# A transformer-layer kernel on eight cores: one of four split buffers given up for two more raw weight slots

## The chip, the cores and the metric

The kernel runs on the 8 cores of one Trainium2 chip. Each core has a matrix engine (TensorE, PE in the profile), a vector engine (VectorE, DVE), a scalar engine (ScalarE, ACT), a general engine (GpSimd, POOL) and an engine that here only issues transfers (SyncE, SP); 16 DMA engines per core move data between device memory and the core's on-chip memory. Each engine works through its own instruction list in order, and waits on semaphores for the others. The metric is the device time in microseconds (us) of the slowest core.

## What is computed

One encoder layer for 256 frames of a new stream and 8 running streams of 16 frames, with d_model 2048, all in float32. Cut to what matters:

```python
def reference(x_prompt, x_sample, ...):
    xp, xs = layer_norm(x_prompt, ...), layer_norm(x_sample, ...)
    mp, st_p = mixer(xp, ..., no cache)            # 8 attention heads + 8 gated-DeltaNet heads,
    ms, st_s = mixer(xs, ..., cache, state)        # one shared input projection w_in, one w_out
    xp, xs = (layer_norm(ALPHA * x + m, ...) for x, m in ((xp, mp), (xs, ms)))
    xp, xs = (layer_norm(ALPHA * x + swiglu(x, w_gate, w_up, w_down), ...) for x in (xp, xs))
    return xp, xs, keys, values, logf, states, conv tails

def swiglu(x, w_gate, w_up, w_down):
    return (jax.nn.silu(x @ w_gate) * (x @ w_up)) @ w_down
```

All weights pass through every core once. A core makes the keys and values of its head for all rows it needs (256 + 16), and everything else for 48 rows of its own.

## The kernel before

**Pieces.** The weights are cut into 408 pieces of 128 x 1024 float32 (512 KB), which every core streams through in one fixed order (ORDER, PIECE_OF): 0 to 47 are 24 key/value tiles of two pieces each, 48 to 63 two blocks of queries, 64 to 79 eight more key/value tiles, 80 to 111 four blocks (queries and gate), 112 to 143 the four blocks of w_out (eight pieces each), then comes the LayerNorm, 144 to 319 the 22 gate and up blocks of the feed-forward, 320 to 407 the four blocks of w_down with 22 pieces each, then the last LayerNorm.

**What one piece goes through.** SP transfers it from device memory into a slot (weights_sp, line 511). ScalarE writes its rounded high part into w_hi (split_act, line 395), VectorE the remainder into w_lo (split_dve, line 402), and TensorE multiplies with both: kv_piece (line 424) with 24 matmuls of 128 x 272 per piece, own_piece (line 455) with 4 matmuls of 128 x 512. There are SPLIT = 4 pairs of w_hi and w_lo; piece g uses pair g % SPLIT, so split_act waits until piece g - SPLIT has been multiplied (w_used). In the loop over g, ScalarE and VectorE first split piece g + SPLIT and then do their other steps of g; TensorE multiplies piece g and then does its steps. The other steps are, by stage: in the key/value tiles a convolution and the pieces of a triangular solve (tick), then attention, and per block an evacuation on ScalarE (line 474), a fold on TensorE (line 480) and a residual or an activation on VectorE (lines 1487, 1510).

**Slots.** choose_transfers lays out at build time which transfer brings which pieces into which slots. RING = 3 slots ("raw") are there for the whole kernel. 22 others are parts of tiles whose first use is over ("over_xs", "region_..." and so on); each opens at a fixed piece (OPEN_AT: 6 at piece 86, which is 7 past the last key/value piece, 3 at 95, 6 at 106, 5 at 126, 2 at 135), and five of them close again. From piece 95 on the slots listed in PAIRED are filled two at a time by one transfer of 1 MB. The planner always takes the unit whose content is oldest. SP issues the transfers in that order and, before each, waits until the slot's last piece has been split (w_split, which VectorE counts), and before a slot's first use until the data that lay there is no longer needed (slot_free). So a transfer that waits holds up all that are behind it.

**Entry.** Before the main loop, entry_act and entry_dve normalise and split the input in four quarters, and each quarter's loop turn also splits one weight piece (lines 684 and 669).

Of the kernel before, what the change touches and what calls it, by code (L numbers as in the profile page):

```python
# [53 lines left out]
PW = UNITS * P  # L54
CW = 512

RING = 3
SPLIT = 4
GK, GV, FKT, FVT, KV_TILES = (H * n for n in range(5))
HALF = 64  # L60
PQ = HALF + NQ
# [18 lines left out]
HST_SLOTS = 5  # L80


OPEN_AT = [0] * RING + [XS_FREE] * (HST_SLOTS + 1) + [XS_FREE + 9] * 3 + [LAST_PIECE[B_FQ + 1] + 11] * 6 + [LAST_PIECE[B_OUT - 1] + 15] * 5 + \
    [LAST_PIECE[B_OUT - 1] + 24] * 2
CLOSED_AT = [LAST_PIECE[B_FFN + 1 + 4 * (n - RING)] - 9 if RING <= n < RING + HST_SLOTS else PIECES for n in range(len(OPEN_AT))]


PAIRS_FROM = XS_FREE + 9
PAIRED = [(0, 1)] + [(RING + n, RING + n + 1) for n in (0, 2)] + [(RING + HST_SLOTS + n, RING + HST_SLOTS + n + 1) for n in (4, 6, 10, 12, 15)]


def choose_transfers():

    last, transfers, g = [-1] * len(OPEN_AT), [], 0
    while g < PIECES:
        paired = {n: pair for pair in PAIRED for n in pair} if g >= PAIRS_FROM else {}
        units = [paired.get(n, (n,)) for n in range(len(OPEN_AT)) if n == paired.get(n, (n,))[0]]
# [12 lines left out]
LOADS = [sum(1 for first, unit, _ in TRANSFERS if first <= g and unit[0] == QUEUE_OF[g]) for g in range(PIECES)]  # L110
LAST_IN_HST = [max(g for g in range(PIECES) if SLOT[g] == RING + n) for n in range(HST_SLOTS)]
TURN_LAG = 2
# [89 lines left out]
def encoder_layer(nc, d):  # L202
# [3 lines left out]
    def sem(name):  # L206
        if name not in sems:
            sems[name] = top.enter_context(nc.semaphore(name))
        return sems[name]

    def sb(name, shape):
        return top.enter_context(nc.sbuf_tensor(name, shape, F32))

    with top:

        raw = sb("raw", [P, RING, PW])
        w_hi, w_lo = (top.enter_context(nc.sbuf_tensor(n, [P, SPLIT, PW], F32R)) for n in ("w_hi", "w_lo"))
        xs_at = nc.sbuf_base
# [23 lines left out]
        def carve(region, at, *shape):  # L242
# [97 lines left out]
        past_mst = (KF + KD) * 2 * HALF  # L340
        homes = [(raw[:].rearrange("p n c -> p (n c)"), n * PW) for n in range(RING)] + [(over_xs[:], n * PW) for n in range(HST_SLOTS)] + \
            [(over_xs[:], past_mst), (of_vcb, 0), (region_vm[:], 0), (region_z[:], H * P)] + \
# [20 lines left out]
        def dve_link(dve, ins):  # L363

            chain["dve"] += 1
            ins.then_inc(sem("dve_chain"), 1)
            dve.wait_ge(sem("dve_chain"), chain["dve"])
# [20 lines left out]
        def split_act(act, g):  # L388

            if g >= PIECES:  # L390
                return
            act.wait_ge(sem(f"w_loaded{QUEUE_OF[g]}"), 16 * LOADS[g])
            if g >= SPLIT:
                act.wait_ge(sem("w_used"), g - SPLIT + 1)
            nc.scalar.activation(w_hi[:, g % SPLIT, :], slots[SLOT[g]], ACT.Copy).then_inc(sem("w_high"), 1)  # L395

        def split_dve(dve, g):

            if g >= PIECES:
                return  # L400
            dve.wait_ge(sem("w_high"), g + 1)
            nc.vector.tensor_tensor(w_lo[:, g % SPLIT, :], slots[SLOT[g]], w_hi[:, g % SPLIT, :], ALU.subtract)\  # L402
                .then_inc(sem("w_split"), 1)
# [9 lines left out]
        def kv_piece(pe, g):  # L413
# [5 lines left out]
            for u in range(UNITS):  # L419
# [3 lines left out]
                for j, (w, x) in enumerate(((w_hi, xs_hi), (w_hi, xs_lo), (w_lo, xs_hi))):  # L423
                    last = nc.tensor.matmul(bank[tile % 2][:, 0:KV], w[:, g % SPLIT, c], x[:, k, :],  # L424
                                            start=(k == 0 and j == 0), stop=(k == KD - 1 and j == 2))
# [214 lines left out]
        def row_rsqrt(dve, t):  # L640

            n = ROWS[t]
            y, x, tmp = (row_rstd[0:n, t, j:j + 1] for j in range(3))
            dve_link(dve, nc.vector.tensor_scalar(x, row_mean[0:n, t, 1:2], 1e-5, None, ALU.add))
            rsqrt(dve, y, x, tmp)

        def entry_dve(dve):
            V = nc.vector
            V.memset(cv, 0.0)
            for t in X_ORDER:  # L650
                n = ROWS[t]
                dve.wait_ge(sem(f"x_in{t}"), 16)
                for j in range(4):
                    last = V.bn_stats(row_stats[0:n, t, j, :], x_rows[t][:, j * CW:(j + 1) * CW])  # L654
                dve_link(dve, last)
                dve_link(dve, V.bn_aggr(row_mean[0:n, t, :], row_stats[0:n, t].rearrange("p j s -> p (j s)")))
                row_rsqrt(dve, t)
                V.tensor_scalar(x_rows[t], x_rows[t], row_mean[0:n, t, 0:1], row_rstd[0:n, t, 0:1], ALU.subtract, ALU.mult)\
                    .then_inc(sem("rows_scaled"), 1)
            dve.wait_ge(sem("vecs_in"), 16)  # L660
            for q in range(4):
                for k in (4 * q + 1, 4 * q + 3):
                    dve.wait_ge(sem("rows_turned"), k + 1)
                    V.tensor_scalar(xn[:, k, :], bank[2 + k % ENTRY_BANKS][:, 0:NT], vecs[:, 0, k:k + 1], vecs[:, 1, k:k + 1],
                                    ALU.mult, ALU.add).then_inc(sem("xn_ready_dve"), 1)
                k = slice(4 * q, 4 * q + 4)
                dve.wait_ge(sem("x_high"), q + 1)
                V.tensor_tensor(xs_lo[:, k, :], xn[:, k, 0:KV], xs_hi[:, k, :], ALU.subtract).then_inc(sem("xs_ready"), 1)
                split_dve(dve, q)
            dve.wait_ge(sem("wgs_high"), 1)  # L670
            V.tensor_tensor(wgs[:, :, 24:48], wg, wgs[:, :, 0:24], ALU.subtract).then_inc(sem("wgs_ready"), 1)

        def entry_act(act):
            act.wait_ge(sem("vecs_in"), 16)
            for q in range(4):
                for k in (4 * q, 4 * q + 2):
                    act.wait_ge(sem("rows_turned"), k + 1)
                    nc.scalar.activation(xn[:, k, :], bank[2 + k % ENTRY_BANKS][:, 0:NT], ACT.Identity,
                                         scale=vecs[:, 0, k:k + 1], bias=vecs[:, 1, k:k + 1]).then_inc(sem("xn_ready_act"), 1)
                act.wait_ge(sem("xn_ready_act"), 2 * q + 2)  # L680
                act.wait_ge(sem("xn_ready_dve"), 2 * q + 2)
                k = slice(4 * q, 4 * q + 4)
                nc.scalar.activation(xs_hi[:, k, :], xn[:, k, 0:KV], ACT.Copy).then_inc(sem("x_high"), 1)
                split_act(act, q)
            act.wait_ge(sem("consts_in"), 16 * 2)
            nc.scalar.activation(wgs[:, :, 0:24], wg, ACT.Copy).then_inc(sem("wgs_high"), 1)

# [887 lines left out]
        with nc.Block() as block:  # L1575
# [71 lines left out]
            @block.scalar  # L1647
            def _(act):
                entry_act(act)
                steps = {T_SUMS: sums_act, T_V0: v0_act, T_V1B: v1b_act, T_STATE: state_act, T_GROW: grow_act}  # L1650
                own_steps = {G_SILU - 1: q_act, G_RMS: rms_act, G_OTURN + 1: mix_act,
# [48 lines left out]
            @block.vector  # L1700
            def _(dve):
                entry_dve(dve)
                steps = {T_SUMS: sums_dve, T_NORM: norms_dve, T_KS0: ks0_dve, T_V0: v0_dve, T_V1: v1_dve, T_GROW - 1: masked_dve,
                         T_GROW: grow_dve, T_SS: ss_dve}
# [131 lines left out]
```

## Time and profile before

| what | us |
|---|---|
| median of 3 runs (lowest, highest) | 889.64 (888.32, 891.05) |
| the profiled execution's own time | 889.59 |
| its span on core 6, the slowest | 887.8 |
| spans of the 8 cores | 881.0 to 887.8 |
| busy on core 6: TensorE, VectorE, ScalarE | 765.0, 679.8, 502.2 |

Shares of the whole span mix stages with different limits, so the kernel is read in windows. On core 6 the stages are: entry (until 67 us), key/value tiles and the first two blocks (67 to 347), the last blocks of projections with attention (347 to 437), output blocks (437 to 478), LayerNorm (478 to 490), feed-forward (490 to 868), and the end with the last LayerNorm (868 to 888). In a window, an engine whose busy time equals the window's width sets the pace there; a DMA share of 1.00 means that the transfers do. The chain of waits follows the work that ended last back from the end, and so tells which engine or transfer each moment hung on. In a timeline row, what stands in brackets is how long the engine stood idle before the instruction and who released it.

### The profile page before, as it was taken

The numbers are of one execution on the slowest core, as the hardware profiler recorded it, in microseconds if no ns is written. First come the engines' busy times: TensorE is split into PE (matmuls) and PEld (weight loads), VectorE is DVE, ScalarE is ACT, GpSimd is POOL, SyncE is SP. The second block draws the span as 40 slices with busy tenths as digits, with TensorE's granted clock in tenths as the row PEclk, the third lists the DMA queues.
The fourth block names the chain that finished last, engine by engine and source line by source line (L and its number), as shares of the span: only waits on it lengthen the run. The fifth ranks groups of instructions, "written<-read, shape, count | busy, mean of one in ns | idle before, by whom it ended". The sixth has DMA issues, their size and how long they took to land.

```text
span 887.8 us, 11214 instructions; the slowest of 8 cores (881.0 to 887.8 us)
## 1 busy us (share of the span) xinstructions
PE 765.0 (86%) x4226; PEld 616.0 (69%) x4226; DVE 679.8 (77%) x933; ACT 502.2 (57%) x694; POOL 37.3 (4%) x61
## 2 busy tenths in 40 slices
PE   0889999999998998989886999888888798787875
PEld 0579999999988997867665666655455565455543
DVE  6667788876895437574898999987788787777776
ACT  0545554442334345445675788876676676666662
POOL 1030010100000003200000000000000000000000
PEclk9989999999999999899898899999999998997998
DMA  8224544453554445997999999999999999999991
GB/s 261 90 92 143 177 147 142 136 183 110 190 159 138 140 144 169 329 326 272 307 336 347 311 337 347 321 342 346 325 344 342 326 344 340 325 347 341 330 354 45
DMA packets 48279, 224.27 MB, mean 253 GB/s; under 512 B 5725, under 2 KB 6525, under 8 KB 35629
## 3 DMA queue, kind: packets, MB, share of 16 engines
q1 hardware_dynamic: 46721, 218.51, 73.6%
q0 software_dynamic: 1504, 5.04, 1.8%
q8 instruction: 33, 0.54, 0.2%
q14 instruction: 21, 0.17, 0.1%
HBM read 219.78 MB, written 3.76 MB: 252 GB/s over the span
## 4 chain that ended last, share of the span: by engine, by line
PE 40%; DMA 32%; DVE 23%; ACT 4%; issue 2%; SPq 0%; ACTq 0%; DVEq 0%
PE bank L424 22%; DVE w_lo L402 15%; DMA region_ext<-in_w 11%; DMA region_vn<-in_w 9%; DMA region_x<-in_w 6%; PE bank L455 5%; ACT w_hi L395 3%; DMA raw<-in_w 3%; DMA over_xs<-in_w 2%; PE bank L622 2%; PE bank L990 1%; PE bank L1006 1%; DVE region_t L1017 1%; DVE region_x L1014 1%; DVE region_vn L654 1%
## 5 line engine op out<-in xcount | busy, mean ns | idle before, releaser
L402 DVE TENSOR_TENSOR w_lo<-raw,w_hi 128x1024 fp32r<-128x1024 f32 x134 | 161.6, 1225 | 98.4 <-ACT w_hi L395 97.9
L455 PE MATMUL bank<-w_hi,xst 128*128 128x512 f32 x448 | 199.3, 445 | 32.1 <-DVE w_lo L402 26.6
L395 ACT ACTIVATE w_hi<-raw 128x1024 fp32r<-128x1024 f32 x134 | 139.3, 1053 | 128.2 <-PE bank L424 68.6
L424 PE MATMUL bank<-xs,w_hi 128*128 128x272 f32 x1024 | 202.8, 297 | 0.6 <-ACT region_x L1565 0.6
L455 PE MATMUL bank<-w_lo,xst 128*128 128x512 f32 x448 | 183.6, 410 | 0.0
L424 PEld LDWEIGHTS bank<-xs,w_hi 128*128 128x128 f32 x1024 | 165.1, 193 | 1.5 <-ACT region_x L1565 0.8
L455 PEld LDWEIGHTS bank<-w_hi,xst 128*128 128x128 f32 x448 | 88.5, 198 | 91.9 <-DVE w_lo L402 60.6
L424 PE MATMUL bank<-xs,w_lo 128*128 128x272 f32 x512 | 150.2, 293 | 0.0
L455 PE MATMUL bank<-w_hi,xs 128*128 128x512 f32 x240 | 108.2, 451 | 23.4 <-DVE w_lo L402 21.4
L455 PE MATMUL bank<-w_lo,xs 128*128 128x512 f32 x240 | 100.3, 418 | 0.0
L424 PEld LDWEIGHTS bank<-xs,w_lo 128*128 128x128 f32 x512 | 98.5, 192 | 0.0
L455 PEld LDWEIGHTS bank<-w_lo,xst 128*128 128x128 f32 x448 | 88.9, 199 | 13.5
L455 PEld LDWEIGHTS bank<-w_hi,xs 128*128 128x128 f32 x240 | 48.7, 203 | 57.5 <-DVE w_lo L402 29.0
L402 DVE TENSOR_TENSOR w_lo<-region_ext,w_hi 128x1024 fp32r<-128x1024 f32 x56 | 66.2, 1221 | 10.4 <-ACT w_hi L395 10.0
L402 DVE TENSOR_TENSOR w_lo<-over_xs,w_hi 128x1024 fp32r<-128x1024 f32 x48 | 57.4, 1223 | 16.1 <-ACT w_hi L395 15.9
L395 ACT ACTIVATE w_hi<-region_ext 128x1024 fp32r<-128x1024 f32 x56 | 56.5, 1050 | 20.1 <-DMA region_ext<-in_w 17.9
L395 ACT ACTIVATE w_hi<-over_xs 128x1024 fp32r<-128x1024 f32 x48 | 49.2, 1052 | 22.2 <-DMA over_xs<-in_w 12.2
L455 PEld LDWEIGHTS bank<-w_lo,xs 128*128 128x128 f32 x240 | 49.0, 204 | 7.9
L402 DVE TENSOR_TENSOR w_lo<-region_t,w_hi 128x1024 fp32r<-128x1024 f32 x30 | 35.9, 1221 | 9.5 <-ACT w_hi L395 9.2
L480 PEld LDWEIGHTS bank<-cn,region_a 128*128 128x128 f32 x272 | 36.6, 199 | 7.7 <-ACT region_a L474 5.4
L402 DVE TENSOR_TENSOR w_lo<-region_vn,w_hi 128x1024 fp32r<-128x1024 f32 x28 | 33.5, 1221 | 9.5 <-ACT w_hi L395 9.1
L480 PE MATMUL bank<-cn,region_a 128*128 128x96 f32 x272 | 37.2, 282 | 2.2 <-ACT region_a L474 2.0
(353 smaller groups left out, 989.5 us busy)
## 6 DMA issues: line engine op xcount, KB each, us to landing
raw<-in_w SPq DMA_DIRECT2D x104, 512.0 KB, 4.2
region_ext<-in_w SPq DMA_DIRECT2D x28, 1024.0 KB, 23.8
over_xs<-in_w SPq DMA_DIRECT2D x30, 512.0 KB, 17.9
raw<-in_w SPq DMA_DIRECT2D x15, 1024.0 KB, 21.9
region_t<-in_w SPq DMA_DIRECT2D x15, 1024.0 KB, 22.8
region_vn<-in_w SPq DMA_DIRECT2D x14, 1024.0 KB, 26.0
region_x<-in_w SPq DMA_DIRECT2D x13, 1024.0 KB, 27.2
over_xs<-in_w SPq DMA_DIRECT2D x9, 1024.0 KB, 14.8
```

Of the source, the lines that this page charges most:

```text
L395: nc.scalar.activation(w_hi[:, g % SPLIT, :], slots[SLOT[g]], ACT.Copy).then_inc(sem("w_high"), 1)
L402: nc.vector.tensor_tensor(w_lo[:, g % SPLIT, :], slots[SLOT[g]], w_hi[:, g % SPLIT, :], ALU.subtract)\
L424: last = nc.tensor.matmul(bank[tile % 2][:, 0:KV], w[:, g % SPLIT, c], x[:, k, :], start=(k == 0 and j == 0), stop=(k == KD - 1 and j == 2))
L455: last = nc.tensor.matmul(bank[b % 2][:, :], rows[:, k, :], w[:, g % SPLIT, c], start=(k == 0 and w is w_hi), stop=(g == LAST_PIECE[b] and ...
L480: last = nc.tensor.matmul(bank[b % 2][:, i * 96:(i + 1) * 96], ev(b)[:, i * P:(i + 1) * P], const("fold"), start=True, stop=True)
L622: last = nc.tensor.transpose(bank[2 + k % ENTRY_BANKS][:, t * P:t * P + n], x_rows[t][:, k * P:(k + 1) * P], ident[0:n, 0:n])
L654: last = V.bn_stats(row_stats[0:n, t, j, :], x_rows[t][:, j * CW:(j + 1) * CW])
L990: last = nc.tensor.matmul(bank[2 + g][:, m * P:(m + 1) * P], a_tile(j), U[:, j, :], start=True, stop=True)
L1006: last = nc.tensor.matmul(bank[2 + g][:, m * P:(m + 1) * P], T[:, j, :], Z[:, j, :], start=True, stop=True)
L1014: ins = V.tensor_tensor(U[:, at, :], U[:, at, :], tiles(bank[2 + g][:, 0:m * P], m), ALU.subtract)
L1017: ins = V.transpose(T[:, at, :], U[:, at, :])
```

## The change

The ring of permanent raw slots grows from 3 to 5, and the pairs of split buffers shrink from 4 to 3. The two new slots, with numbers 2 and 3 of the ring in the pair, are filled by one 1 MB transfer from piece 95 on (PAIRED); slot 4 of the ring takes single pieces, as slot 2 did. The on-chip memory in use stays the same: two raw slots more, one w_hi and one w_lo less, all of 4 KB per partition. The entry's four turns split only the first three pieces; piece 3 is split by the main loop at g = 0.

```diff
-RING = 3
-SPLIT = 4
+RING = 5
+SPLIT = 3
...
-PAIRED = [(0, 1)] + [(RING + n, RING + n + 1) for n in (0, 2)] + [(RING + HST_SLOTS + n, RING + HST_SLOTS + n + 1) for n in (4, 6, 10, 12, 15)]
+PAIRED = [(0, 1), (2, 3)] + [(RING + n, RING + n + 1) for n in (0, 2)] + [(RING + HST_SLOTS + n, RING + HST_SLOTS + n + 1) for n in (4, 6, 10, 12, 15)]
...
-                split_dve(dve, q)
+                if q < SPLIT:
+                    split_dve(dve, q)
...
-                split_act(act, q)
+                if q < SPLIT:
+                    split_act(act, q)
```

Since RING and SPLIT enter everywhere, three other things move. choose_transfers lays out 27 slots in place of 25 and makes 310 transfers in place of 314. A split waits for the piece three before it rather than four. And the split that stands at the head of loop turn g is that of piece g + 3, with the turn's other steps behind it as they were.

On SP, from the key/value pieces to the opening of the slots at pieces 86, 95 and 106, the issues stood so (raw is the ring; 128x2048 is a pair):

```order
L511 DMA raw<-in_w 128x1024 x84
L511 DMA over_xs<-in_w 128x1024 x6
L511 DMA raw<-in_w 128x1024 x3
L511 DMA vcb<-in_w 128x1024
L511 DMA region_vm<-in_w 128x1024
L511 DMA region_z<-in_w 128x1024
L511 DMA over_xs<-in_w 128x2048 x2
L511 DMA over_xs<-in_w 128x1024 x2
L511 DMA raw<-in_w 128x1024
L511 DMA raw<-in_w 128x2048
```

And now:

```order
L511 DMA raw<-in_w 128x1024 x84
L511 DMA over_xs<-in_w 128x1024 x6
L511 DMA raw<-in_w 128x1024 x3
L511 DMA vcb<-in_w 128x1024
L511 DMA region_vm<-in_w 128x1024
L511 DMA region_z<-in_w 128x1024
L511 DMA raw<-in_w 128x1024
L511 DMA over_xs<-in_w 128x2048 x2
L511 DMA over_xs<-in_w 128x1024 x2
L511 DMA raw<-in_w 128x2048
```

The other slots open at the same place among the transfers; one single piece into the ring stands ahead of the pairs of over_xs, and further down a second pair into the ring is added to each round.

On VectorE, at the end of the entry, the fourth quarter was followed by a split (L402) and then the gate weights' remainder (xst<-dec,xst):

```order
L668 TENSOR_TENSOR xs<-region_x,xs 128x1088
L402 TENSOR_TENSOR w_lo<-raw,w_hi 128x1024
L671 TENSOR_TENSOR xst<-dec,xst 128x16x24
L402 TENSOR_TENSOR w_lo<-raw,w_hi 128x1024 x2
L819 TENSOR_SCALAR region_cv<-region_ext,cw 128x275
L821 SCALAR_TENSOR_TENSOR region_cv<-region_ext,cw,region_cv 128x275 x3
```

And now:

```order
L668 TENSOR_TENSOR xs<-region_x,xs 128x1088
L672 TENSOR_TENSOR xst<-dec,xst 128x16x24
L402 TENSOR_TENSOR w_lo<-raw,w_hi 128x1024 x2
L821 TENSOR_SCALAR region_cv<-region_ext,cw 128x275
L823 SCALAR_TENSOR_TENSOR region_cv<-region_ext,cw,region_cv 128x275 x3
```

The split of piece 3 moved behind the gate weights' remainder, and with it every later one: the two splits ahead of a convolution are of pieces one lower than before.

## Rows read from the trace of the kernel before

**Rows 1.** Windows of core 6: us, width, busy us (instructions) per engine, clock, DMA share, GB/s.

```profile
67.00:347.00 280.00, 275.69 (x2153) 267.62 (x2153) 203.03 (x348) 121.43 (x246) 10.52 (x21) 1.00 0.46 149
347.00:372.00 25.00, 20.33 (x121) 17.53 (x121) 16.49 (x26) 12.39 (x17) 10.71 (x14) 0.86 0.93 302
...
437.00:478.00 41.00, 36.51 (x167) 27.77 (x166) 38.74 (x40) 33.78 (x39) 1.91 (x2) 1.00 1.00 338
...
505.00:566.00 61.00, 57.60 (x253) 41.18 (x252) 60.79 (x64) 53.82 (x61) 0.00 (x0) 1.00 0.99 338
566.00:868.00 302.00, 250.47 (x939) 166.26 (x938) 242.95 (x232) 208.20 (x222) 2.86 (x3) 0.93 1.00 337
```

**Rows 2.** Chain that ended last, DMA stage: start us, us, what.

```profile
566.72 27.50 DMA region_x<-in_w
```

**Rows 3.** Windows around the two stretches with DMA idle, columns as above.

```profile
416.00:428.00 12.00, 11.28 (x63) 8.74 (x62) 5.90 (x8) 7.63 (x14) 0.00 (x0) 1.00 0.50 168
494.00:500.00 6.00, 6.00 (x24) 4.50 (x23) 5.16 (x5) 5.31 (x6) 0.00 (x0) 0.89 0.72 240
```

**Rows 4.** The chain in the key/value tiles, columns as in rows 2.

```profile
161.01 6.05 PE bank L424 x48
168.16 6.05 PE bank L424 x48
```

**Rows 5.** Timeline, VectorE, key/value tiles: start us, us, instruction, count, [idle before].

```profile
164.22 2.36 DVE L402 TENSOR_TENSOR w_lo<-raw,w_hi 128x1024 fp32r<-128x1024 f32 x2
...
172.18 2.35 DVE L402 TENSOR_TENSOR w_lo<-raw,w_hi 128x1024 fp32r<-128x1024 f32 x2
```

**Rows 6.** Timeline, all engines, 366 to 372 us.

```profile
367.96 1.23 DVE L402 TENSOR_TENSOR w_lo<-over_xs,w_hi 128x1024 fp32r<-128x1024 f32 x1 [0.80 <-ACT w_hi L395]
...
368.31 0.39 PE L455 MATMUL bank<-w_lo,xst 128*128 128x512 f32 x1
...
369.67 0.85 PE L1229 MATMUL bank<-region_t,region_vn 128*48 128x128 f32 x6 [0.98 <-DVE region_vn L1196]
```

**Rows 7.** The chain in the output blocks.

```profile
456.34 6.90 DVE w_lo L402 x6
...
466.27 6.90 DVE w_lo L402 x6
```

**Rows 8.** Timeline, all engines, one output block.

```profile
454.75 0.40 PE L455 MATMUL bank<-w_lo,xs 128*128 128x512 f32 x1
...
455.25 2.96 ACT L395 ACTIVATE w_hi<-region_ext 128x1024 fp32r<-128x1024 f32 x3 [1.30 <-PE bank L455]
...
456.34 3.50 DVE L402 TENSOR_TENSOR w_lo<-region_ext,w_hi 128x1024 fp32r<-128x1024 f32 x3 [0.26 <-ACT w_hi L395]
...
458.25 0.39 PE L455 MATMUL bank<-w_hi,xs 128*128 128x512 f32 x1
...
458.47 0.39 PE L455 MATMUL bank<-w_lo,xs 128*128 128x512 f32 x1
```

**Rows 9.** Timeline, SP's own DMA issues around the LayerNorm.

```profile
480.86 15.97 SPq L511 DMA_DIRECT2D raw<-in_w  x2
499.23 0.33 SPq L511 DMA_DIRECT2D region_t<-in_w  x1
```

**Rows 10.** DMA issues, 496 to 500 us: count, KB each, us to landing.

```profile
raw<-in_w SPq DMA_DIRECT2D x1, 1024.0 KB, 5.5
region_t<-in_w SPq DMA_DIRECT2D x1, 1024.0 KB, 7.5
```

**Rows 11.** Timeline, TensorE and ScalarE behind the LayerNorm.

```profile
491.31 0.63 PE L455 MATMUL bank<-w_hi,xst 128*128 128x512 f32 x1
...
491.73 0.63 PE L455 MATMUL bank<-w_lo,xst 128*128 128x512 f32 x1
...
494.16 1.06 ACT L395 ACTIVATE w_hi<-raw 128x1024 fp32r<-128x1024 f32 x1 [0.65 <-PE bank L455]
...
495.75 2.01 ACT L395 ACTIVATE w_hi<-region_t 128x1024 fp32r<-128x1024 f32 x2 [0.53 <-PE bank L455]
```

## The prediction, made before the changed kernel ran

> **What bounds the kernel now.** I first read the windows, stage by stage [rows 1], then the chain of waits, then the timelines at the places where the chain changes engine. From 67 to 347 us TensorE is busy 275.69 of 280 us and the DMA engines only 0.46 of the time: TensorE alone sets the pace, and lost time there stays lost. From 437 to 478 and from 505 to 566 VectorE is busiest (38.74 of 41, 60.79 of 61) and DMA is at 0.99 to 1.00 too: transfers and w_lo run at nearly one pace. From 566 to 868 DMA has a share of 1.00 and the chain jumps from one landing of weights to the next, as over the 27.50 us from 566.72 [rows 2]: here only the moment at which the last byte lands counts. So the end is set by the DMA engines' work after 347 us and by every gap in it. There are two: 12 us at 416 to 428 with a share of 0.50 (6.0 us idle), and 6 us at 494 to 500 with 0.72 (1.7 us idle) [rows 3].
>
> One piece is 0.524 MB; at the 337 GB/s of the long DMA stage [rows 1] it takes 1.56 us. The sum is made against the profiled execution's own 889.6 us, which is the median of the runs shown within 0.1.
>
> **What the change takes away: the fourth split buffer.** In the loop of piece g, ScalarE and VectorE split piece g+4 before their other work of g. Now it is g+3, so a piece is ready where the next one used to be.
>
> *Key/value tiles.* A tile is two pieces and 6.05 us of TensorE, one tile every 7.15 us [rows 4], so the second piece is wanted 3.03 us after the tile's first matmul. VectorE does one pair of w_lo per tile, but 7.95 us apart, with next to no idle time between [rows 5]: it falls back 0.8 us per tile. Before, the pair at 172.18 is the two pieces of the tile after the one of 168.16, wanted from 175.31 on (7.15 later), with room to spare. After, its first is the second piece of the tile at 168.16, wanted at 171.19. The pair takes 2.35, so its first half ends about 1.2 after its start, at 173.4: 2.2 us late. For the pair at 164.22 and the tile at 161.01 the same sum gives 165.4 against 164.04, 1.4 late. So the delay grows by 0.8 a tile, and 2.2 is the whole of it, not one of several losses: VectorE's heavy steps end after this pair and the cover comes back. Bounds: 0.6, if VectorE could have started its pairs 1.6 earlier, of which these rows show none; 3.0, one more step of 0.8. I take **+2.2**. TensorE has no slack until 347, so it stays.
>
> *347 to 372.* At the end of this stage VectorE has one split (367.96) ahead of the state step whose result TensorE awaits at 369.67 [rows 6]. That split is of one piece more than the loop needs; after, the one before it stands there, and TensorE can go on when its own piece ends, at 368.31 + 0.39 = 368.7: **−1.0**, bounds −1.0 and 0 (the transfer may be the last anyhow).
>
> *Output blocks.* Per block of eight pieces the chain takes 9.93 us (466.27 − 456.34), and VectorE is on it with one w_lo per 1.135 us (6.90 for six, of which the last is a whole 1.22) [rows 7]. One turn of a buffer is in the timeline [rows 8]: a piece's last matmul ends at 455.15, w_hi starts at 455.25, w_lo at 456.34, and that piece's last matmul ends at 458.86: 3.7 us. Shared by four buffers that is 0.93 per piece, below VectorE's 1.135; shared by three it is **1.24**, above it. The loop becomes the bound. Eight pieces take 9.92; a block's own steps (evacuation, fold, residual, row sum) add 0.85 before (9.93 − 8 × 1.135). With three buffers they add between nothing, if all fall into the 0.1 us by which VectorE now waits per piece, and the whole 0.85. As the evacuation and the fold lie inside the turn on ScalarE and TensorE, I take 10.6 per block: 31 pieces from the first split ahead to the LayerNorm, 0.67 × 31 / 8 = **+2.6**, bounds 0 and +3.3 (10.77).
>
> Together the last output piece is 2.2 − 1.0 + 2.6 = 3.8 late (bounds −0.4 and 6.3).
>
> *The feed-forward* gets the same 1.24 to 1.3 a piece, but that is under DMA's 1.56; the pieces in store are worked off later than 566, and nothing of it reaches the end.
>
> **What it adds: two raw slots.** 27 slots take the place of 25. Two pieces more lie in the chip ahead of any stop. At 347 they were loaded in the key/value stage, whose DMA share of 0.46 costs nothing. At 416 to 428 I cost them at nothing, for the order (the SP rows above) opens the same slots at the same pieces, and what SP waits for there is stores and splits, not the ring. At the LayerNorm they count: before, SP stood from 480.86 until a split let the next raw transfer go at 496.51, and the one after went at 499.23 [rows 9]. After, those two pieces have been issued ahead of the stop, and the first transfer behind it is the one of 499.23. It waits for the same split as the one at 496.51, now 3.8 late, plus one turn at the clock of that moment: w_hi rows there are 1.59 apart (495.75 − 494.16) [rows 11], since the third buffer is freed one piece later. So it goes at 496.5 + 3.8 + 1.6 = 501.9. Before, it landed 7.5 after 499.23, at 506.7, behind the other; alone, the other landed in 5.5 [rows 10]. After: 501.9 + 5.5 = 507.4. From there on the transfers follow one another at the DMA's pace: **+0.7 in the end**. Put otherwise: the end moves by the delay at the LayerNorm less 3.1 us, the two pieces.
>
> **Smaller parts.** Pairing (2, 3) makes four transfers fewer (310 for 314). At a DMA share of 1.00 their fixed part lies under the next transfer: 0, and the bound is rival E. The last transfer is one piece instead of a pair, so one w_lo fewer may follow the last landing: −1.1 (VectorE's 1.135) to 0, taken as 0, since TensorE's pieces follow too. The entry's fourth split moves behind three small steps; nothing waits for it until the third piece is used. Sum: 889.6 + 0.7 = **890.3**; with the bounds of the delay (−0.4 to 6.3), 886.1 to 892.8.
>
> **Rivals.**
> *B, slower:* the loop of three lets TensorE wait so often that its clock falls to the low one of its two levels, 1.2 for 2.4 GHz. Matmuls at the low level start 0.42 us apart (491.31, 491.73) [rows 11], at the full level 0.23 (458.25 and 458.47 of the same piece) [rows 8]: a piece's four take 0.8 longer, the turn 4.5, a piece 1.50 instead of 1.24. If half of the 31 pieces run so, they lose 4.0 more, the delay is 7.8 and the end +4.7: **894.3**; if all do, 898. Decisive from a delay of 5.8 (3.1 + 2.7). For it: the stage of 347 to 372, in which TensorE has waits, has a mean clock of 0.86 [rows 1], and the change puts waits into the output blocks. Against it: the full clock in 437 to 566 so far. The Trainium skill (Perfetto Trace Analysis, Optimization Strategy) says that a gap which keeps repeating can mean too few buffers; ScalarE's 1.30 us wait for TensorE in each turn [rows 8] is such a gap at four already, and by that rule the change goes the wrong way.
> *C, faster:* the two slots fill the gaps they aim at. With the start at 347 (−3.1 for the pieces in store, +2.2 for TensorE's delay) and the 1.7 us at 494 to 500 closed that is −2.6; if at 416 to 428 they take up one piece of the 6.0 us idle, −1.6 more: **885.4**. It needs a delay at the LayerNorm near nothing. For it: the gaps are real. Against it: VectorE's rows in the key/value tiles and the turn of 3.7.
> *D, slower:* the two slots don't hold more at the LayerNorm, since SP issues in order and an earlier transfer may stand in front with its own wait. Then the −3.1 is missing: **893.4**. Against it: the raw transfers stand last before the stop in SP's rows [rows 9].
> *E, faster:* each transfer costs its fixed part. A 1 MB transfer alone took 5.5 [rows 10] where 1 MB at the long stage's pace takes 3.1; four times 2.4 is −9.6: **880**. Against it: share 1.00 with 25 slots in flight. The Trainium skill (DMA: Bandwidth & Descriptors, Measured) has the rule to batch to 1 MiB or more for three quarters of peak; the trace's 337 GB/s, with halves and wholes mixed, shows nothing left to win by it.
>
> **How the numbers follow.** The forecast has 0.54, B 0.24, C 0.12, D 0.07, E 0.03. Likeliest: 890.3. A measurement of this kernel can tell about 0.3% (2.7 us) from no change: under 887.0 is faster, over 892.3 slower. C and E give faster 0.15, B and D slower 0.31, the forecast same 0.54. The range runs from 886.0 (the bound, and a part of C) to 895.0 (B in part, and D).
>
> **What would show it.** Key/value: w_lo rows in the chain from 161 to 181, and the stage's end 2.2 later, near 349.5. Output blocks: 10.6 per block instead of 9.93, ScalarE and VectorE idle for TensorE in every turn. LayerNorm: two raw pieces more in flight, the next transfer at about 502. After it: DMA chain until 869. Wrong, if TensorE's clock in 437 to 480 is below 0.95 (B), if the gap around the LayerNorm is gone (C), or if DMA's share around 416 to 428 has changed from 0.50, which I took as unmoved.

## The result, and the profile of the changed kernel

The changed kernel took 906.66 us (median of four, 906.27 to 908.45), the kernel before on the same chip 890.22 (888.32 to 891.05): a ratio of 1.0197 [1.0182, 1.0211]. (Every ratio here is to the kernel before on the same chip; in brackets stands its 95% interval.) The forecast was 890.3, with a range up to 895.0. This number can't be read as the change's own effect: in each of these four executions one to three pairs of neighbouring cores (0 and 1, 2 and 3, ...) ran longer at a lower granted clock, as it befalls the kernel before now and then, too. In three later measurements, each on another chip, the change gave 1.0046, 1.0045 and 1.0046 (below): **0.45%, or 4.0 us on 889.64, thus some 893.7.** That is slower by more than a measurement can confuse with no change, and it lies inside the forecast's range, but 4.0 is not 0.7. The two differences, from 0.7 to 4.0 and from there to 906.66, are taken apart below.

The profiled execution took 906.57 us. First the spans of its cores (span, mean granted clock):

```profile
core 0: 904.8 us, clock 0.931
core 1: 900.2 us, clock 0.943
core 2: 886.0 us, clock 0.970
...
core 6: 887.0 us, clock 0.966
```

Six cores end at 886.0 to 893.0 (881.0 to 887.8 before); 0 and 1 set the time. The clock and DMA lines of the page, which shows core 0, say where in the span (40 slices):

```profile
PEclk9988888888999999799999699999999999999997
DMA  8424544443464454999899799999999999999990
```

From the third slice to the tenth the clock stands at 8 tenths. Two windows of core 0 (columns as in rows 1) put a number to it:

```profile
67.00:223.00 156.00, 156.00 (x1114) 155.35 (x1113) 110.19 (x216) 71.15 (x169) 3.85 (x13) 0.81 0.43 135
223.00:347.00 124.00, 120.08 (x924) 113.95 (x923) 80.29 (x107) 44.59 (x66) 3.24 (x6) 1.00 0.49 149
```

Cores 0 and 1 were granted 0.81 from 63 to 224 us, where TensorE is the bound, and none of the other six was. At the end of that stretch core 0 is 14.2 us behind the mean of the other six and core 1 13.5; at the last piece it is 15.6 and 11.3. This is the size of the 13 us by which 906.66 exceeds 893.7.

The forecast's own steps are therefore read on core 6, which had no such stretch. (Its span, 887.0, is no longer than the 887.8 of before: it is ahead of its earlier self by 2.5 us already at piece 1 and by 3.6 at piece 3, and loses much as the others do from there on.) Its windows, the stages of rows 1 (the fourth is shown from 505, where rows 1 has it) and the two gaps of rows 3:

```profile
67.00:347.00 280.00, 274.06 (x2131) 265.28 (x2131) 200.90 (x337) 121.49 (x245) 10.51 (x21) 1.00 0.44 147
347.00:372.00 25.00, 22.30 (x127) 18.88 (x127) 16.55 (x25) 11.31 (x17) 10.70 (x14) 0.80 1.00 328
437.00:478.00 41.00, 37.00 (x158) 24.80 (x156) 36.97 (x38) 32.73 (x35) 0.00 (x0) 1.00 1.00 341
505.00:566.00 61.00, 55.44 (x231) 36.89 (x230) 57.81 (x60) 51.76 (x56) 1.91 (x2) 1.00 1.00 332
566.00:868.00 302.00, 251.69 (x976) 162.62 (x975) 249.60 (x240) 219.43 (x231) 0.96 (x1) 0.98 0.99 335
416.00:428.00 12.00, 8.18 (x46) 6.11 (x45) 8.03 (x17) 7.10 (x11) 0.00 (x0) 1.00 0.73 230
494.00:500.00 6.00, 5.46 (x20) 3.40 (x20) 4.99 (x5) 4.64 (x6) 0.95 (x1) 0.94 0.25 61
```

VectorE's busy time in 437 to 478 falls from 38.74 to 36.97: it waits now. The clock there is 1.00 on this core; the other cores come with the rivals, below. The gap at 416 to 428 has a DMA share of 0.73 where it had 0.50, and the one at 494 to 500 has 0.25 where it had 0.72 [rows 3]: one gap shrank, the other grew.

The chain of waits of the same core, in the key/value tiles and in the output blocks (start us, us, what), answers to rows 4 and 7:

```profile
168.60 1.15 DVE w_lo L402
...
169.79 3.29 PE bank L424 x24
...
174.17 6.05 PE bank L424 x48
...
458.73 3.50 DVE w_lo L402 x3
...
469.35 3.50 DVE w_lo L402 x3
```

VectorE's w_lo is now in the chain of the key/value tiles, and TensorE's run of 6.05 is cut in two around it. The output block takes 10.62 us (469.35 − 458.73), where it took 9.93. At the LayerNorm SP's own issues are:

```profile
479.40 0.33 SPq L511 DMA_DIRECT2D raw<-in_w  x1
498.40 2.91 SPq L511 DMA_DIRECT2D over_xs<-in_w  x3
```

The issues before the stop now go on to 479.40; the next one is at 498.40. On this core that is 20.04 after TensorE's last output piece (478.36); the forecast put it at 501.9, 20.35 after its own (477.75 + 3.8).

So the tiles, the output block and the restart behind the LayerNorm look as the forecast said, on this core; the gap at 416 to 428, which it took as unmoved, does not, and where the rest of the 4.0 us is lost had to be found. Letters for theories in the expectations below are those of the experiments, not the rivals of the prediction.

### The profile page after: what moved, and what is told of

It reads as the page before. It is cut to its first block, busy times and chain, and to the rows that moved or that the text cites. A ratio compares the mean times of both kernels' runs of the same rounds, so it can differ in the third digit from the quotient of the medians.

```text
span 904.8 us, 11211 instructions; the slowest of 8 cores (886.0 to 904.8 us)
## 1 busy us (share of the span) xinstructions
PE 781.3 (86%) x4226; PEld 620.2 (69%) x4226; DVE 681.7 (75%) x933; ACT 511.3 (57%) x694; POOL 34.9 (4%) x61
## 4 chain that ended last, share of the span: by engine, by line
PE 48%; DMA 24%; DVE 20%; ACT 6%; issue 2%; ACTq 0%; SPq 0%; DVEq 0%
PE bank L424 23%; PE bank L455 12%; DVE w_lo L402 11%; DMA region_x<-in_w 9%; DMA region_vn<-in_w 6%; DMA raw<-in_w 6%; ACT w_hi L395 5%; DMA region_t<-in_w 3%; PE bank L992 1%; PE bank L1008 1%; PE bank L480 1%; DVE region_t L1019 1%; DVE region_x L1016 1%; DVE region_vn L654 1%; DMA region_a<-in_x 1%
## 5 line engine op out<-in xcount | busy, mean ns | idle before, releaser
L402 DVE TENSOR_TENSOR w_lo<-raw,w_hi 128x1024 fp32r<-128x1024 f32 x157 | 189.1, 1222 | 115.1 <-ACT w_hi L395 114.6
L395 ACT ACTIVATE w_hi<-raw 128x1024 fp32r<-128x1024 f32 x157 | 163.4, 1054 | 157.1 <-PE bank L424 95.8
L455 PE MATMUL bank<-w_hi,xst 128*128 128x512 f32 x448 | 198.9, 444 | 39.7 <-DVE w_lo L402 34.8
L424 PE MATMUL bank<-xs,w_hi 128*128 128x272 f32 x1024 | 214.2, 309 | 1.2 <-ACT region_x L1567 0.6
L455 PE MATMUL bank<-w_lo,xst 128*128 128x512 f32 x448 | 180.6, 403 | 0.0
L424 PEld LDWEIGHTS bank<-xs,w_hi 128*128 128x128 f32 x1024 | 177.5, 210 | 2.6 <-ACT region_x L1567 0.8
L455 PEld LDWEIGHTS bank<-w_hi,xst 128*128 128x128 f32 x448 | 86.8, 194 | 106.0 <-DVE w_lo L402 69.6
L424 PE MATMUL bank<-xs,w_lo 128*128 128x272 f32 x512 | 155.7, 304 | 0.0
L455 PE MATMUL bank<-w_hi,xs 128*128 128x512 f32 x240 | 109.6, 457 | 26.2 <-DVE w_lo L402 24.6
L424 PEld LDWEIGHTS bank<-xs,w_lo 128*128 128x128 f32 x512 | 107.2, 209 | 0.0
L455 PE MATMUL bank<-w_lo,xs 128*128 128x512 f32 x240 | 99.0, 412 | 0.0
L455 PEld LDWEIGHTS bank<-w_hi,xs 128*128 128x128 f32 x240 | 47.7, 199 | 70.7 <-DVE w_lo L402 40.1
L455 PEld LDWEIGHTS bank<-w_lo,xst 128*128 128x128 f32 x448 | 87.2, 195 | 11.7
L402 DVE TENSOR_TENSOR w_lo<-over_xs,w_hi 128x1024 fp32r<-128x1024 f32 x44 | 53.1, 1227 | 20.3 <-ACT w_hi L395 19.9
L402 DVE TENSOR_TENSOR w_lo<-region_ext,w_hi 128x1024 fp32r<-128x1024 f32 x50 | 59.4, 1222 | 11.6 <-ACT w_hi L395 11.3
L395 ACT ACTIVATE w_hi<-region_ext 128x1024 fp32r<-128x1024 f32 x50 | 51.7, 1055 | 18.0 <-DMA region_ext<-in_w 13.1
L395 ACT ACTIVATE w_hi<-over_xs 128x1024 fp32r<-128x1024 f32 x44 | 46.0, 1054 | 22.2 <-PE bank L455 19.9
L455 PEld LDWEIGHTS bank<-w_lo,xs 128*128 128x128 f32 x240 | 47.9, 199 | 6.6
L480 PEld LDWEIGHTS bank<-cn,region_a 128*128 128x128 f32 x272 | 35.4, 191 | 4.9 <-ACT region_a L474 2.2
L402 DVE TENSOR_TENSOR w_lo<-region_t,w_hi 128x1024 fp32r<-128x1024 f32 x26 | 31.2, 1222 | 9.3 <-ACT w_hi L395 9.1
L402 DVE TENSOR_TENSOR w_lo<-region_vn,w_hi 128x1024 fp32r<-128x1024 f32 x26 | 31.4, 1223 | 7.5 <-ACT w_hi L395 7.0
L480 PE MATMUL bank<-cn,region_a 128*128 128x96 f32 x272 | 35.1, 272 | 1.4 <-ACT region_a L474 1.4
```

The costliest lines, as they stand in the source:

```text
L455: last = nc.tensor.matmul(bank[b % 2][:, :], rows[:, k, :], w[:, g % SPLIT, c], start=(k == 0 and w is w_hi), stop=(g == LAST_PIECE[b] and ...
L480: last = nc.tensor.matmul(bank[b % 2][:, i * 96:(i + 1) * 96], ev(b)[:, i * P:(i + 1) * P], const("fold"), start=True, stop=True)
```

## Experiments

### The parts of the change

Four kernels on one chip: the change without its slots, with the slots opened later, with one slot only, and once more as it is.

```diff
-RING = 5
+RING = 3
-PAIRED = [(0, 1), (2, 3)] + ...
+PAIRED = [(0, 1)] + ...
```

> Three split buffers with the old ring of three raw slots and the old pairs: the change's loss without its gain. In the changed kernel's profile cores 0 and 1 (904.8 and 900.2 us) have a granted TensorE clock of 0.81 from 63 to 224 us, the other six cores (886.0 to 893.0) do not. Theory S (the loop of three buffers brings the clock down): some pairs of cores show a mean clock near 0.93 to 0.94 and spans of about 905, as with the change. Theory R (the two raw slots, loaded at the start, bring it down): no core under 0.95. The undisturbed cores should be 3 us slower than with the two slots, about 890 to 896, since the lead at the LayerNorm is missing. Theory N (neither, only chance of the chip): none.

Measured: 904.55, ratio 1.0133 [1.0106, 1.0161]. Without the slots the change costs 11.8 us: the lost split buffer, and the split that moves in the entry with it.

```diff
-OPEN_AT = [0] * RING + ...
+OPEN_AT = [0] * 3 + [XS_FREE] * (RING - 3) + ...
```

> The changed kernel, but ring slots 3 and 4 open only after the last key/value piece (at the index of the xs slots): nothing of the first 347 us differs from three buffers with the old ring. Theory S: pairs of cores with a clock near 0.93 and about 905 us. Theory R: no such pair, 889 to 892 us.

Measured: 899.49, 1.0071 [1.0049, 1.0093]. Opened with the late ring, the slots are worth less, but they still recover 5.5 us of the 11.8.

```diff
-RING = 5
+RING = 4
-PAIRED = [(0, 1), (2, 3)] + ...
+PAIRED = [(0, 1)] + ...
```

> One raw slot more instead of two, no second ring pair, three split buffers. Theory S: pairs of cores with the clock near 0.93, about 905. Theory R: fewer or none, as one extra early transfer remains; undisturbed cores between the change and the old ring, 888 to 893.

Measured: 897.0, 1.0052 [1.0033, 1.0072]. One slot does nearly all of it.

The changed kernel again, with no edit:

> The changed kernel once more, to count how many of its executions have pairs of cores at the lower clock. If it belongs to the kernel (S or R): in nearly every execution at least one pair near 0.93, 904 to 909 us. If it was chance (N): most executions without it, about 889 to 893.

Measured: 897.47, 1.0046 [1.0031, 1.0061]. So the 1.0197 is not what the change does, and the slots give 1.0133 − 1.0046 = 0.87%, 7.8 us, where I had 3.1 from two pieces in store. Theories S and R of these expectations, a low clock by the three buffers or by the two slots, are not borne out: in none of these four traces was a core granted 0.81. The traces show why the slots give more. Counted by the bytes of weights that have landed (mean of eight cores), the pieces are 83.7 without the slots and 85.5 with them at 347 us: two pieces, as forecast. At 428 they are 124.9 and 128.4, at 490 they are 163.6 and 167.8. The DMA engines idle 6.4 us of 408 to 432 without the slots and 2.4 with them. On core 0, without and with:

```profile
424.00:432.00 8.00, 7.26 (x43) 5.48 (x42) 3.67 (x3) 4.36 (x8) 0.00 (x0) 1.00 0.19 58
424.00:432.00 8.00, 4.90 (x23) 3.29 (x21) 7.55 (x20) 4.71 (x7) 0.00 (x0) 1.00 0.95 300
```

I had costed this gap at nothing.

### Where the rest of the 4.0 us arises

On a second chip: the kernel before against itself, the change a third time, the change without its second pair, and with the slots opened from piece 24 on.

The kernel before, with no edit:

> The kernel before, unchanged, so that its trace and the changed kernel's come from one chip. Time as the kernel before (ratio 1.00), no core with a clock of 0.81. Pieces landed at 347, 428, 490, 510, 566 us (mean of the cores): about 85.6, 128.4, 167.6, 179.2, 214.9 as in the first trace, if that chip is like the first.

Measured: 893.07, 1.0006 [0.9992, 1.0019].

The change, with no edit:

> The changed kernel on the same chip as the kernel before. Undisturbed executions: 4 to 5 us over the kernel before (ratio 1.004 to 1.006). Theory L (the delay at the LayerNorm and a longer stop there take more than two slots give back): pieces landed are level at 347 and 490 us, and 1.5 to 2.5 behind at 510. Theory G (lost evenly, by a slower DMA): behind by growing amounts in 530 to 860. And if the clock of 0.81 belongs to the kernel: about half of its executions at 904 to 918 us.

Measured: 896.70, 1.0045 [1.0029, 1.0061].

```diff
-PAIRED = [(0, 1), (2, 3)] + ...
+PAIRED = [(0, 1)] + ...
```

> Five ring slots and three split buffers, but slots 2 and 3 take single pieces. If pairing them helps, as the rule for larger transfers has it: slower than the change by up to 2 us. If a pair costs, since it waits for two splits and frees two slots at once: faster by 1 to 2 us. My own sum: within 0.5 us of the undisturbed change.

Measured: 896.81, 1.0043 [1.0027, 1.0058]. Filling the slots as a pair is worth nothing, as in the sum.

```diff
-OPEN_AT = [0] * RING + ...
+OPEN_AT = [0] * 3 + [24] * (RING - 3) + ...
```

> The changed kernel, with ring slots 3 and 4 open only from piece 24 (some 125 us): the entry's burst of transfers is that of three slots, the lead at 347 us that of five. Undisturbed time as the change (within 1 us). If the burst at the entry is what brings the clock of 0.81 (theory R): no execution over 902 us. If the three buffers do (theory S), or chance: some as the change.

Measured: 896.22, 1.0040 [1.0026, 1.0054]. Keeping the two slots closed for the first 24 pieces changes nothing.

The first two of these traces, on one chip and with no core granted 0.81, tell where the delay arises. For each piece there is a moment at which TensorE signals that it is done with it; the table has the difference, change less before, as a mean of eight cores. The last column is the same for a later run, on another chip, that puts one thing back (the entry's order, below).

| after piece | stage just ended | at (before), us | change − before | entry put back − before |
|---|---|---|---|---|
| 3 | entry | 61.0 | +2.2 | +0.05 |
| 27 | first key/value tiles | 141.4 | +2.2 | +0.05 |
| 35 | tiles with VectorE's other steps | 169.9 | +4.8 | +2.6 |
| 86 | end of key/value | 361.9 | +4.6 | +2.3 |
| 90 | 347 to 372 | 372.1 | +3.9 | +1.6 |
| 107 | 372 to 424 | 423.7 | +1.6 | −0.7 |
| 121 | first output block | 446.6 | +3.9 | +1.5 |
| 143 | last output block | 474.3 | +5.8 | +3.5 |

The first row is the surprise: 2.2 us are lost at the very entry, before any loop of three buffers turns. How the total splits differs from execution to execution: against the first trace of before, on its own chip (cores 2 to 7), the change is 0.9 late after piece 3, 2.2 after piece 90, 1.7 after 107 and 6.0 after 143.

### The entry

In the entry, TensorE has to wait for a chain of VectorE's small steps before it can do the gate's last product (L637) and go on with the first key/value tiles. The timelines of core 1, change and before (the line numbers of VectorE are two higher in the change), show this place; in brackets is the idle time before an instruction and who ended it. The changed kernel:

```profile
50.89 0.88 POOL L554 CAST xst<-region_x 128x832 fp32r<-128x832 f32 x1
...
51.85 1.99 POOL L556 TENSOR_TENSOR xst<-region_x,xst 128x832 fp32r<-128x832 f32 x1
51.97 1.90 DVE L844 SCALAR_TENSOR_TENSOR ks<-region_cv 128x16 f32<-128x16 f32 x1
...
54.45 0.39 PE L637 MATMUL bank<-cn,region_z 48*128 48x48 f32 x3 [4.03 <-DVE region_z L697]
```

The kernel before:

```profile
51.83 1.13 POOL L554 CAST xst<-region_x 128x832 fp32r<-128x832 f32 x1
52.14 0.85 DVE L842 SCALAR_TENSOR_TENSOR ks<-region_cv 128x16 f32<-128x16 f32 x1
...
53.04 1.95 POOL L556 TENSOR_TENSOR xst<-region_x,xst 128x832 fp32r<-128x832 f32 x1
...
53.57 0.39 PE L637 MATMUL bank<-cn,region_z 48*128 48x48 f32 x3 [2.21 <-DVE region_z L695]
```

The step "ks" on 16 elements a partition takes 1.90 while GpSimd's L556 runs and ends with it; before, it came a little earlier against GpSimd's steps, stood beside the end of L554 and took 0.85. TensorE waits 4.03 for 2.21. Behind the longer wait it ran at a granted clock of 0.5 for 3.4 to 6.8 us, on all eight cores; behind waits of either length before, on four of eight in the one trace and seven in the other. In the traces of the table L637 starts 1.1 us later (means of 54.61 and 53.49), which is half of the 2.2; the other half is lost in the matmuls behind it, where the low clock falls. The Trainium skill (SBUF — State Buffer, "SBUF: two separate sides") says that VectorE and GpSimd share a pair of ports that one holds for a whole instruction, among others where a VectorE step has two SBUF inputs and GpSimd's reads SBUF; the trace agrees, as 1.90 ends with L556.

In the first trace of before, 3 of 8 cores have ks at 1.90 (core 6 is one), in the second 1 of 8; in all four of the change 8 of 8. The reason to test: the split of the fourth piece, which the change moves behind these steps, no longer stands ahead of VectorE's and ScalarE's work for the gate, so TensorE does its gate products sooner, and GpSimd's casts, which follow them (L632 releases L553), start sooner against ks. Two edits test it (the first on a third chip): GpSimd's casts held back, in both kernels (its first wait was for the gate's products; now also for TensorE to be done with three pieces), and the entry's order put back.

```diff
     pool.wait_ge(sem("gates_ps"), 1)
+    pool.wait_ge(sem("w_used"), 3)
```

In the changed kernel:

> The changed kernel, with GpSimd's two casts of its own rows (lines 554 and 556) held back until three pieces have been multiplied. In the traces on one chip piece 3 is done at 61.0 us before and 63.3 after (mean of the cores): where line 842/844 on VectorE (ks) runs beside these casts it takes 1.90 us and TensorE stands 4.03 us, where it runs alone 0.85 and 2.2. Before, half of the cores escape, after none. Theory E (this collision is the entry's loss, and the delay at the LayerNorm passes on): ks 0.85 on all cores, piece 3 at 59 to 61, the end 2 to 3 us earlier than the change, ratio 1.000 to 1.003. Rival (the entry's delay is absorbed before the end): ratio 1.004 to 1.006 as the change.

Measured: 893.03, 1.0008 [0.9998, 1.0018]; the same edit in the kernel before:

> The kernel before with the same delay of GpSimd's casts. Theory E: all cores have ks at 0.85, piece 3 at 59 to 60.5 (mean 61.0 before), and the slowest core gains 1 to 3 us: ratio 0.997 to 0.999. Rival (absorbed): 1.000.

Measured: 891.31, 0.9981 [0.9971, 0.9991]. The timeline of core 1 of the changed kernel with this edit:

```profile
51.81 0.17 DVE L845 SCALAR_TENSOR_TENSOR ks<-region_cv 128x16 f32<-128x16 f32 x1
...
52.56 0.39 PE L638 MATMUL bank<-cn,region_z 48*128 48x48 f32 x3 [1.94 <-DVE region_z L698]
...
56.28 0.46 POOL L554 MEMSET xst<- 128x192 f32 x2 [9.87 <-PE bank L424]
```

Alone, ks takes 0.17, on all eight cores in both kernels; so the 0.85 that the expectation takes for a step alone was lengthened too, by the end of L554. Holding the casts back is worth 1.0046 − 1.0008 = 3.4 us in the change and 1.7 us in the kernel before, which has a part of the collision too. The kernel before with this edit beats both kernels.

### The stop at the LayerNorm

On the same third chip: behind the LayerNorm the first transfer, issued 18.6 us after the last output piece in the kernel before, goes 19.9 after it in the change (means of eight cores). It brings the pair of pieces 173 and 174 then, and so waits until the last pieces of both slots, 148 and 149, have been split; a single 173 would wait for 148 alone. Slots 7 and 8 as singles:

```diff
-... + [(RING + n, RING + n + 1) for n in (0, 2)] + ...
+... + [(RING + n, RING + n + 1) for n in (0,)] + ...
```

> The changed kernel with slots 7 and 8 (of the xs slots) filled singly. In its layout the first transfer behind the LayerNorm's stop is the pair 173-174, which waits for the split of piece 149; as single pieces 173 waits for 148 only. Theory L (the stop at the LayerNorm passes on to the end): the first transfer goes some 1.3 to 1.6 us earlier than with the pair, and the end is 1 to 1.5 us earlier: ratio 1.003. Rival (transfers are at full share anyhow, and a pair is cheaper): 1.0045 or more.

Measured: 895.27, 1.0031 [1.0017, 1.0044]; the transfer goes 18.57 after the last output piece, 1.35 sooner. The time is 0.15% or 1.3 us lower, but the intervals overlap (this one reaches to 1.0044). With both edits, the casts and the singles:

> The changed kernel with both edits, GpSimd's casts later and slots 7 and 8 single. Theories E and L add up: ratio 0.998 to 1.001. If either is absorbed: 1.002 to 1.005.

Measured: 891.60, 0.9990 [0.9979, 1.0001], 1.6 us below the casts alone, at the edge of the intervals.

### The order of the entry, and the singles in the kernel before

On a fourth chip. The change, with no edit, once more:

> The changed kernel once more, as the baseline for the next one and as a fourth measurement: in the first, on one chip, 1.0197 of the kernel before, with cores at a clock of 0.81 in 63 to 224 us; on two other chips 1.0046 and 1.0045 without it. If the clock belongs to the change: again near 1.02. If not: 1.003 to 1.006, 4 to 5 us over the kernel before.

Measured: 896.78, 1.0046 [1.0033, 1.0060]; no core was granted 0.81 in its trace. The entry's order of before in the change (all four first pieces are split ahead, as before, and the loop starts to split one turn later):

```diff
-    if q < SPLIT:
-        split_dve(dve, q)
+    split_dve(dve, q)
...
-    split_dve(dve, g + SPLIT)
+    if g:
+        split_dve(dve, g + SPLIT)
```

(and the same for ScalarE).

> The changed kernel with its entry undone: piece 3 is split in the entry's fourth turn again, ahead of the gate weights' remainder, and loop turn 0 splits nothing. Theory O (the order of the entry decides whether GpSimd's casts reach the port before ks): ks at 0.85 on about half of the cores instead of 1.90 on all eight, piece 3 done at 60 to 62 (63.3 with the change), ratio to the kernel before 1.001 to 1.004, below the change. Rival (the third buffer itself decides, as w_lo of piece 4 waits for piece 1): ks at 1.90 on all cores, ratio as the change.

Measured: 894.19, 1.0014 [0.9999, 1.0028]. Core 1:

```profile
51.27 0.84 DVE L842 SCALAR_TENSOR_TENSOR ks<-region_cv 128x16 f32<-128x16 f32 x1
...
52.17 1.94 POOL L556 TENSOR_TENSOR xst<-region_x,xst 128x832 fp32r<-128x832 f32 x1
...
52.70 0.55 PE L637 MATMUL bank<-cn,region_z 48*128 48x48 f32 x3 [2.06 <-DVE region_z L695]
```

ks is at 0.85 on all eight cores, the delay after piece 3 is gone (table, last column), and with it 0.32%, 2.8 us. The moved split is the cause of the lost time at the entry. Last, the kernel before with the casts held back and with slots 0 and 1 as singles:

```diff
+    pool.wait_ge(sem("w_used"), 3)
...
-PAIRED = [(0, 1)] + ...
+PAIRED = ...
```

> The kernel before with GpSimd's casts held back, and with the pair of raw slots 0 and 1 filled singly, so that the first transfer behind the LayerNorm's stop waits for the split of piece 148 instead of 149. Theory L: 1 to 1.5 us better than with the casts alone (0.9981): 0.9965 to 0.998. Rival (more transfers cost as much as the earlier start gives): 0.998 to 1.000.

Measured: 892.90, 0.9997 [0.9987, 1.0006]: a miss. The first transfer behind the LayerNorm goes 16.94 after the last output piece, 1.66 sooner than with the casts alone (18.60), and yet the time is longer than with the casts alone (0.9981); why is open. It is not shown, then, that an earlier restart behind the LayerNorm shortens the time, and the 1.3 and 1.6 us of the two runs with singles above may be noise in part.

The trace of this run shows something else. Its page, of core 5:

```profile
PEclk9998888888999999898999899999999999998996
```

Cores 4 and 5 were granted 0.81 for 158.3 us from 67 us on, and were 16.7 us behind the six others at piece 56. This kernel has four split buffers and three raw slots: the 0.81 of the first measurement does not need the change.

## Why the prediction missed, step by step

**The step that failed for 906.66** is the price of the key/value stage. The sum has TensorE there at the full clock of rows 1, adds 2.2 us, and puts a lower clock in that stage at nothing (rival B looks for one in the output blocks alone). On cores 0 and 1 the clock was 0.81 from 63 to 224 us, and 13.5 and 14.2 us were lost. It was absent in the other three traces of the change and present in one kernel with four split buffers; what brings it stays open, and so does why all four executions of the first measurement had it.

**The step that failed for the 4.0 us** is one that the prediction costed at nothing: "The entry's fourth split moves behind three small steps; nothing waits for it until the third piece is used." Nothing waits for the split, that is true, but what had stood behind it came sooner, GpSimd's casts among it, and they met a VectorE step that TensorE waits for. Measured: 2.8 us by putting the entry's order back and 3.4 by holding the casts back. I had asked who waits for the moved step, and not what its going lets loose. In the trace of before the collision was there to see, on 3 of 8 cores.

**The rest of the sum**, with the entry put back, gave 1.0014, +1.2 us [−0.1, 2.5], for a forecast of 0.7. But there the kernel before still has the collision on some cores and the change on none. With the casts held back in both kernels, the cleaner comparison, the change costs 1.0008 / 0.9981, 2.4 us (1.2 to 3.7): more than 0.7. By its terms (table, last column):

- Key/value tiles: +2.2 forecast, +2.5 measured between pieces 27 and 35. It comes in three steps of 0.8 and one of 0.1, as the sum had it.
- 347 to 372: −1.0 forecast, −0.7 measured.
- Output blocks: a block of 10.6 forecast, 10.62 measured; the term as a whole was mis-sized, +2.6 forecast, +4.2 measured from piece 107 to 143. After piece 121 a block loses 0.67, as forecast; up to there, with the first block, 2.2 are lost. That this is the stock of pieces split ahead, which shrinks by one, is my reading; no run tests it.
- Not forecast: −2.3 between pieces 90 and 107. In that trace of the kernel before TensorE does the attention's first products (L1360 to L480) at the low clock on half of the cores and partly so on the others; in the change at the full one on all. In the first trace of before only one core does them wholly at the low clock, and the stretch from 90 to 107 takes 50.3 us there, 51.6 in the second and 49.3 in the change. Core 6 of the kernel before, second trace:

```profile
387.40 0.76 PE L1360 MATMUL bank<-cn,region_x 112*128 112x112 f32 x3
...
392.68 1.18 PE L480 MATMUL bank<-cn,region_a 128*128 128x96 f32 x8
```

and of the change:

```profile
394.11 0.51 PE L1362 MATMUL bank<-cn,region_x 112*128 112x112 f32 x3
...
396.94 1.03 PE L480 MATMUL bank<-cn,region_a 128*128 128x96 f32 x8
```

From the one to the other 5.28 us and 2.83. In the change the low clock falls earlier (on its core 2, L455 from 392.77 to 394.90 starts 0.43 apart), on cores that have it there at all. Why it costs less there no run tests. The last two misses, +1.6 and −2.3, nearly cancel: the delay at the last output piece is 3.5 where I had 3.8, so 3.8 is right partly by luck, and against the first trace of before, where the −2.3 is smaller, it would not be.

- The LayerNorm: the end moves by "the delay at the LayerNorm less 3.1 us, the two pieces". This term was mis-sized, by about half. For the change the delay is 5.8 and the end 4.0 later, less 1.8; with the entry put back 3.5 and 1.2, less 2.2; with the casts held back in both kernels 3.4 and 2.4, less 1.0. The first two could still be 3.1 within the intervals of their runs, the third not, and the landed pieces say the same: from 530 to 840 us they are some 2.8, 1.2 and 0.9 fewer than before, which at 1.56 us each is 4.4, 1.9 and 1.4, the delay less 1.4 to 2.0. A split buffer holds a piece too, so five slots and three buffers hold only one piece more than three and four, and one piece is 1.56.
- The 1.24 to 1.3 a piece in the feed-forward: 1.3 between pieces 172 and 200 (1.22 before), under the DMA's 1.56 as expected.
- Pairs: nothing, confirmed. Slots at 416 to 428: costed at nothing, wrong. The DMA share changed from 0.50 to 0.73, which the prediction had named as a sign against it. Still the change as a whole gains little by it: at 347 us it has 85.5 to 85.8 pieces landed where the kernel before has 85.6 and 86.4, since the delay of TensorE takes the one piece more, and on the mean of the cores the DMA engines idle 3.7 us less at 408 to 432 but 2.0 more at 347 to 408 and 3.4 more at 480 to 510 (second chip).

**The rivals.** B (the clock falls in the loop of three, and this costs time) is out: between pieces 121 and 143 no core of the change is at the low level in its four traces. In the first output block most of them are once more, for 3.4 us around 445, and no core of before is, in its two traces; but cores that have it take no longer there, from piece 107 to 121, than those without (24.8 to 25.1 us for 25.3 to 25.4, on the second chip). The repeating wait of 1.30 us that B leans on was ScalarE's, and not one of VectorE, the engine at its limit there (38.74 of 41). C (the gaps close) held for one of its two gaps, but the other grew. D (the slots hold nothing) is out: without them 7.8 us more, and the transfers ahead of the stop reach piece 172 in the change, 170 before; that its 893.4 lies next to 893.7 is chance. E (each transfer's fixed part) is out: with two slots filled singly, 323 transfers for 310, the time is 1.0043 for 1.0045.

## What to carry to other kernels

When a step is moved out of an engine's queue, ask not only who waits for it but what stood behind it and now starts sooner, on that engine and, through semaphores, on others; a place where three cores of eight already show the collision is on an edge that a shift can tip. A buffer that an engine reads from is also store: exchanging one for two slots adds one piece, not two, and leaves fewer buffers in the loop that turns them. Sum up a delay stage by stage against signals of the program, on all cores, since two terms of opposite sign can hide in one right total.

## What the runs showed of the hardware

- A VectorE step of 16 elements a partition takes 0.17 us alone, 0.85 beside the end of a GpSimd cast and 1.90 while a longer GpSimd step runs; TensorE's wait behind it goes from 1.94 to 4.03.
- The granted clock of 0.81 came to a pair of neighbouring cores together, and in that execution not to the other pair of their die: to cores 0 and 1 for 160.5 us from 63 us on in the change, to 4 and 5 for 158.3 from 67 on in a kernel with four split buffers. What was lost there (13.5 to 16.7 us) came through to the end for the most part.
- The last landing is uneven between cores: without the slots its mean is 877.0 us and its latest 882.6, with them, on the same chip, 873.5 and 875.9. In these two traces the slots even out the cores as well as filling the gap.
